# Eleven fetched rows of peer_u per round instead of twelve, and the gates of a group together

### What does this kernel compute?

```python
def blk(xb):                                  # h2 = rms_norm(x)
    ...                                       # top 16 of 128 per half, top 16 of 256 candidates
    idx = jnp.take_along_axis(cidx, j, axis=-1)
    g = jax.nn.softmax(sc, axis=-1)
    ue = u_tab[idx]                           # u_tab, v_tab: (16384, 2048)
    ve = v_tab[idx]
    a = jnp.einsum('td,thkd->thk', xb, ue)
    wgt = g * jax.nn.gelu(a, approximate=False)
    return jnp.einsum('thk,thkd->td', wgt, ve)
```

### Which lines change?

The number of products with fetched rows in a round goes from 12 to 11: each of the six units of a round has two, the last one. The 12 taken from the rounds go to the tail, which has 28 instead of 16. VectorE's rounds are no longer a hardware loop but written out. On TensorE the gates of a group, which stood three steps of k apart (steps 2, 5, 8, 11, and so on through 47), stand together (behind steps 5, 17, 29 and 41 of each half round of 48 steps).

```diff
-TAIL_DOTS = (2, 2, 2, 2, 2, 1, 1, 1, 1, 1, 1)
+TAIL_DOTS = (3, 2, 3, 2, 3, 2, 3, 2, 3, 3, 2)
-DOTS = 12
+DOTS = 11
...
-            def dot(v, i, h2_rows=h2_g):
-
-                j = v * DOTS + i
-                dve.wait_ge(row_loaded[i % NG], v * (16 * DOTS // NG) + 16 * (i // NG + 1))
-                buf = rows[i % NG]
-                V.scalar_tensor_tensor(buf[:, :], buf[:, :], 1.0, h2_rows, ALU.mult, ALU.mult,
-                                       accum_out=dot_g[:, bass.ds(j, 1)]).then_inc(row_taken, 1)
-
-            def some_dot(v, i):
-                dot(v, i, h2_bg if isinstance(v, int) and v * DOTS + i >= SA else h2_g)
+            def dot(j):
+
+                dve.wait_ge(row_loaded[j % NG], 16 * (j // NG + 1))
+                buf = rows[j % NG]
+                V.scalar_tensor_tensor(buf[:, :], buf[:, :], 1.0, h2_g if j < SA else h2_bg, ALU.mult, ALU.mult,
+                                       accum_out=dot_g[:, j:j + 1]).then_inc(row_taken, 1)
...
-                dots = iter(range(DOTS))
+                dots = iter(range(v * DOTS, (v + 1) * DOTS))
                 for b in range(2):
                     for i in range(BU):
                         split(un + (BU * b + i), (BU * b + i + 1) % 2)
-                        some_dot(v, next(dots))
+                        dot(next(dots))
                         next_hot(4 * b + i)
-                        some_dot(v, next(dots))
+                        if BU * b + i < 2 * BU - 1:
+                            dot(next(dots))
                     next_hot(4 * b + 3)
...
-            with dve.Fori(0, SA // DOTS) as v:
-                g_round(v, True)
             dve.wait_ge(h2b_spread, 16 * (BG - 1))
-            for v in range(SA // DOTS, NGB // 2):
+            for v in range(NGB // 2):
                 g_round(v, v < NGB // 2 - 1)
...
-                        at = {3 * x + 2 - KD * i: (lambda x=x, g=gates: g(x)) for x in range(GB) if 0 <= 3 * x + 2 - KD * i < KD}
+                        def four(gq, g=gates):
+
+                            for t in range(4):
+                                g(4 * gq + t)
+
+                        at = {12 * gq + 5 - KD * i: (lambda gq=gq, f=four: f(gq)) for gq in range(4) if 0 <= 12 * gq + 5 - KD * i < KD}
```

More of the change, by code:

```diff
@@ L1454, in weighed_lo @@
                     .then_inc(w_prepped, 1)
-            i = 0
+            i = NGB // 2 * DOTS
             for w in range(U_PV - 13, U_PV + 1):
@@ L1459, in _ @@
                 for _ in range(TAIL_DOTS[w - U_PV + 13] if w < U_PV - 2 else 0):
-                    some_dot(NGB // 2, i)
+                    dot(i)
                     i += 1
@@ L1473, in _ @@
                         weighed_lo(0, h)
-            assert NGB // 2 * DOTS + i == SLOTS
+            assert i == SLOTS
             split(U_PV + 1, 1)
```

### What does the profiler show before the change?

One profiled execution on the slowest core, in us unless ns is written; L12 is line 12 of the kernel. 1 busy time (PEld: TensorE's weight loads), 2 busy tenths in 40 slices (PEclk: granted clock), 3 DMA queues, 4 the chain that ended last, 5 costly groups with the idle time before them and its releaser, 6 DMA issues.

```text
span 3976.7 us, 67084 instructions
## 1 busy us (share of the span) xinstructions
PE 3824.4 (96%) x24995; PEld 3766.2 (95%) x24995; DVE 3051.4 (77%) x3852; ACT 1099.7 (28%) x1126; POOL 1366.4 (34%) x947
## 2 busy tenths in 40 slices
PE   7999999999989998999999999999999999999999
PEld 7989999999989997999999999999999999999999
DVE  6887888778855444486759999998678878888876
ACT  3223323232322112232223333333222222222222
POOL 3333333333334343465542222222123323333320
PEclk9999999999999998999999999999999999999999
DMA  7789888987878998799979999999888989888895
GB/s 281 260 309 326 291 283 293 325 302 267 301 261 302 333 378 293 266 352 341 336 257 381 383 387 380 391 381 390 324 300 346 357 325 341 336 333 340 341 350 189
DMA packets 451683, 1285.16 MB, mean 323 GB/s; under 512 B 34368, under 2 KB 258368, under 8 KB 343360
## 3 DMA queue, kind: packets, MB, share of 16 engines
q1 hardware_dynamic: 372576, 876.99, 61.8%
q0 software_dynamic: 46080, 335.56, 21.4%
q10 hardware_dynamic: 32832, 70.07, 4.6%
HBM read 1070.18 MB, written 345.75 MB: 356 GB/s over the span
## 4 chain that ended last, share of the span: by engine, by line
PE 56%; issue 13%; DVE 11%; DMA 10%; POOL 6%; SPq 2%; ACT 1%; DVEq 1%; ACTq 0%; POOLq 0%
PE ST L1932 19%; PE ST L1843 18%; PE PA L1603 14%; POOL w_lo L654 6%; DVE xg L1111 4%; DMA u_rows<-u_out 4%; DMA w_raw<-w_all 3%; PE ST L1908 2%; DMA rows<-v_rows,v_idx 2%; DVE u_out L1002 1%; DVE w_lo L1407 1%; PE ST L1615 1%; ACT w_hi L709 1%; DVE PA L1502 1%; DVE small L1069 1%
## 5 line engine op out<-in xcount | busy, mean ns | idle before, releaser
L654 POOL TENSOR_TENSOR w_lo<-w_raw,w_hi 128x512 fp32r<-128x512 f32 x612 | 843.1, 1411 | 1181.0 <-ACT w_hi L709 1181.0
L709 ACT ACTIVATE w_hi<-w_raw 128x2048 fp32r<-128x2048 f32 x368 | 703.7, 1913 | 1319.8 <-PE ST L1932 520.6
L1932 PE MATMUL ST<-wt_hi,w_hi 128*128 128x384 f32 x2048 | 686.5, 335 | 10.8 <-DVE w_lo L1407 10.5
L1932 PE MATMUL ST<-wt_lo,w_hi 128*128 128x384 f32 x2048 | 684.9, 334 | 0.0
L1932 PE MATMUL ST<-wt_hi,w_lo 128*128 128x384 f32 x2048 | 684.8, 334 | 0.0
L1407 DVE TENSOR_TENSOR w_lo<-w_raw,w_hi 128x2048 fp32r<-128x2048 f32 x213 | 487.2, 2287 | 160.6 <-ACT w_hi L709 153.3
L682 POOL DMA_INDIRECT rows<-v_rows,v_idx x160 | 324.9, 2031 | 731.8 <-DVE PA L1502 662.7
L1603 PE MATMUL PA<-h_hi,w_hi 128*128 128x272 f32 x2496 | 541.4, 299 | 6.4 <-POOL w_lo L654 6.4
L1603 PE MATMUL PA<-h_hi,w_lo 128*128 128x272 f32 x2496 | 522.0, 291 | 0.0
L1603 PE MATMUL PA<-h_lo,w_hi 128*128 128x272 f32 x2496 | 521.3, 291 | 0.0
L1843 PE MATMUL ST<-h_hi,w_hi 128*128 128x384 f32 x1408 | 508.4, 361 | 2.2 <-ACT h_b L909 1.6
(11 more groups left out here) (272 smaller groups left out, 6268.4 us busy)
## 6 DMA issues: line engine op xcount, KB each, us to landing
w_raw<-w_all SPq DMA_DIRECT2D x368, 1024.0 KB, 7.4
u_in<-w_all SPq DMA_DIRECT2D x128, 1024.0 KB, 8.6
u_rows<-u_out SPq DMA_DIRECT2D x512, 256.0 KB, 7.3
v_rows<-w_all SPq DMA_DIRECT2D x128, 1024.0 KB, 9.7
a_scr<-gb ACTq DMA_DIRECT2D x128, 192.0 KB, 6.7
g_scr<-g_st ACTq DMA_DIRECT2D x24, 1024.0 KB, 11.8
gl_st<-g_scr SPq DMA_DIRECT2D x30, 768.0 KB, 10.3
a_st<-a_scr SPq DMA_DIRECT2D x30, 768.0 KB, 13.0
```

What stands on the lines that cost most here:

```text
L654: ins = pool.tensor_tensor(w_lo[:, slot, cols], raw[:, slot, cols], w_hi[:, slot, cols].bitcast(F32), ALU.subtract)
L709: act.activation(w_hi[:, slot, :], raw[:, slot, :], ACT.Copy).then_inc(hi_ready, 1)
L1932: last = mm(PB[n % 2][:, k, :], a, r_[b][:, c, :], start=(c == 0 and y == 0), stop=(c == GRP - 1 and y == 2))
```

### What were the times without the change?

| what | number |
|---|---|
| time, median of 3 | 3979.33 us |
| profiled execution | 3978.46 us, span 3976.7 us |
| TensorE busy over the span | 3824.4 us (96%) |
| VectorE busy over the span | 3051.4 us (77%) |
| first and last gate (TensorE) | 2075.1 and 2764.5 us |
| last product of peer_u | 2883.4 us |
| nine products without a gate, start to start (2778.97 to 2780.55) | 1.58 us |
| nine products and one gate (2248.07 to 2249.87) | 1.80 us |
| two float32 transposes 128x128 standing together, start to start (2070.82 to 2071.04) | 0.22 us |
| VectorE: one product with a row; the read of its sum | 2.28 to 2.29 us; 0.08 us |
| VectorE: low part of a unit | 2.29 us |
| VectorE's waits for the high part of a unit late in the tail | 1.51 to 6.27 us |

### Faster or slower?

The kernel now needs 0.65% more time.

The changed kernel takes 4008.04 us, the median of 5 runs (3994.86 to 4014.65), against 3979.44 us (3972.38 to 3983.75) for the kernel before on the same chip. The ratio is 1.0065, 95% interval 1.0046 to 1.0084. By this ratio the change costs about 26 us, which puts it at 4005 us, just inside the forecast range; the median of its own runs lies 2 us above that range.

The account below looks back on a forecast made before the run. TensorE was taken to bound loop and tail; transfers make the tail's eleven units 13 to 19 us late, less about 4 us of VectorE's lead: 9 to 15 us of waiting, over 20 at a 4.5 us cadence. Predicted 3993 us, range 3977 to 4006.

Parts of the forecast that it names:

- The loop gives nothing back, since TensorE never waited there: Loop of rounds: one product fewer per round (2.29 + 0.08 us) only widens VectorE's 4 us of slack; no time saved.
- Gates standing together save nothing: TensorE's gates: one alone already costs only 0.22 us; no saving expected, 3 us at most over 384 gates.
- The transposes that the forecast compared them with: TensorE transposes standing together, said to be of the gates' kind and to start every 0.22 us, like a gate alone.
- VectorE's work fits the tail with 1 us to spare, 91.6 us in 92.7: Tail, eleven units: VectorE needs 91.6 us against TensorE's 92.7; it fits only if no row comes late.
- Late rows hold up the low parts, and TensorE with them: Tail: splits stand behind rows in VectorE's order, so TensorE waits for them: 9 to 15 us.
- A unit of the tail takes 9.6 to 10.2 us, 1.2 to 1.7 us too long; 9 to 15 us in all: Tail: moving 2.67 + 1.25 MB per unit at 385 to 410 GB/s exceeds 8.43 us; 13 to 19 us over eleven, less VectorE's lead.
- the lead: Tail: VectorE's head start before the last of the units, about 4 us by its waits for weights' high parts, subtracted from lateness.
- The second estimate: Tail: if a cadence of 4.5 us per row holds for all 28 rows, TensorE waits over 20 us.
- the count of bytes: Tail: a unit with 2.55 rows moves about 2.67 + 1.25 MB, taking 9.6 to 10.2 us at 385 to 410 GB/s.
- The way to the other side: Tail: transfer engines have room, rows come every 3.3 us, gates save 3 us: 3976 us; faster by over 0.3% had 0.05.

### Why was the prediction right in its direction and cause, and too low in size?

A unit is 128 experts of peer_u, for which TensorE needs 8.43 us; its low part is made by VectorE. A row here is one fetch of 128 rows of peer_u, 1 MB, into one of three buffers. The tail is the last 14 units, behind the rounds. The stage is the time from the first to the last product of the 88 units that hold the rounds and the tail.

The main cause of the loss is the fetching of the twelve rows that the change moved from the rounds into the tail. The tail's 28 rows come every 4.3 us where one every 3.3 us is needed, so they come late: VectorE waits for them in order (29.9 us in the tail, 6.9 before), the low part of the next unit stands behind them, and TensorE waits for that (16.3 us, none before). With the rows put back alone the kernel took 3981.15 us (ratio 1.0007); with none of the tail's 28 rows fetched, but all 28 products made, 3975.55 us (0.9987); with all 28 fetched and twelve of the products cut to 16 columns, 4005.24 us (1.0059).

- *The loop gives nothing back, since TensorE never waited there.* Right. TensorE is busy 60.00 us of 60 in the loop before and after, though VectorE has 2.3 us less to do per 60 us. Slack was added to an engine that already had some.
- *Gates standing together save nothing.* Right. Four gates and 36 products took 7.20 us apart and 7.21 us together, and the kernel with only the gates put back took 4002.57 us (ratio 1.0059 against 1.0065 with them grouped). The transposes that the forecast compared them with load 32 columns of weights in the trace, not the 128 of a gate (`128*32` in their lines); the 7.21 us are measured on gates.
- *VectorE's work fits the tail with 1 us to spare, 91.6 us in 92.7.* Right that it fits, too tight in size. The forecast added 2.29 us and a read of 0.08 us, but such products start 2.21 us apart when nothing is waited for (2876.26 and 2878.47 in the trace), and so do low parts and what follows them. At that pace 39 operations are 86 us. With none of the tail's rows fetched the stage took 843.1 us, as before the change (842.7).
- *Late rows hold up the low parts, and TensorE with them.* Right: with no row to wait for, and all of VectorE's products made, the loss was gone (3975.55 us). A single row is hardly slower than before the change (10.0 us from issue to landing, 9.7 before). There are more of them, and each holds one of three buffers for that time. The busy transfer engines are a part of these 10.0 us: with ten 1 MB weight loads left out of the tail, a row landed in 8.1 us and the ratio fell to 1.0027. The Trainium skill says in "DMA: Bandwidth & Descriptors", section "Issuing engines are not separate DMA queues", that transfers started by the sync, scalar and GpSimd engines run on the same 16 DMA engines and interleave; the trace agrees, since weights are issued by the sync engine's queue and rows by GpSimd's, and dropping the one sped up the other.
- *A unit of the tail takes 9.6 to 10.2 us, 1.2 to 1.7 us too long; 9 to 15 us in all.* This is the step that failed, by its size. These are the low parts whose starts bound ten units of the tail (VectorE, kernel after):

```profile
2762.93 2.29 DVE L1407 TENSOR_TENSOR w_lo<-w_raw,w_hi 128x2048 fp32r<-128x2048 f32 x1 [4.73 <-ACT w_hi L709]
...
2874.05 2.29 DVE L1407 TENSOR_TENSOR w_lo<-w_raw,w_hi 128x2048 fp32r<-128x2048 f32 x1
```

That is 11.1 us per unit, 2.7 us too long each and 26.8 us over the ten. The stage grew by 23.9 us, so the lead took about 3, by subtraction. From 2763 to 2874 us the trace has 42.27 MB, 4.23 MB per unit, where the forecast counted 3.92, 2.67 MB of rows and 1.25 MB of weights and results. Left out were the loads of a_st and gl_st for the next stage, eight transfers of 0.39 MB that the tail also issues, in both kernels. The rate was 381 GB/s, just below the assumed 385 to 410. An estimate from these numbers: to fit a unit into 8.43 us the engines would have to move 4.23 MB in it, 502 GB/s, and no fortieth of this stretch shows more than 432.
- The second estimate, carrying the cadence of 4.5 us per row seen in the old tail over to all 28 rows, was named with over 20 us and then weighed less. The measured one is 111.1 us for 26 rows, 4.3 us. Taken literally, 28 rows at 4.5 us are 126 us against 92.7, 29 us too long behind the lead of 4 us; the stage grew by 23.9. It was the nearer guide, as a cadence holds every transfer beside it and the turn of the buffers, which the count of bytes does not.
- The range, 3977 to 4006 us, ended 2 us below the median of the changed kernel's runs, and 1 us above the 4005 us that the ratio gives. The likeliest time, 3993 us, stands for 14 us of loss where 26 were measured. The way to the other side, rows every 3.3 us from engines that had room, did not come about.

In the tail TensorE's granted clock was 0.94 on average from 2787 to 2847 us and 0.91 from there to 2887, after idle times such as 3.91 us. The Trainium skill states in "TensorE: Matmul & The Clock Gate", section "What's actually happening", that the throttled state is the default and activity releases it; the trace agrees, with a product of 0.68 us behind that wait instead of 0.34. The lower clock is no second cause: the chain of work runs through the fetches until 2876 us, and with no row fetched in the tail the granted clock was 1.00 from 2812 to 2860 us.

What stays open: a fourth buffer was not tried, so how much of the 4.3 us per row is the rate of the transfer engines and how much the turn of three buffers is not shown. With ten weight loads left out, TensorE still waited 7.3 us for low parts at 345 GB/s (2787 to 2847 us, against 400 with all loads), which points to the buffers having a part. The kernel with no fetches in the tail was 0.13% faster than the one before (0.9974 to 0.9999), and its trace shows no gain in the stage itself. The kernel with the rows put back showed a 3.7 us wait of TensorE in its one trace and a stage 6 us longer than before; how often the old tail waits a little is not known.

### What carries over to other kernels?

Before moving work between stages, price the stage that receives it in every resource, the transfers as well as the engine: the tail had VectorE time to spare for twelve more products, but its transfer engines already stood at a busy share of 1.01, and each moved row is 1 MB. Where the same operation already runs there, take its measured cadence beside a count of bytes; the count here forgot a stream. Where one engine runs two kinds of work in order, an operation that waits for data delays what stands behind it, even if that was ready, and taking load off an engine that nobody waits for gained nothing here.

### What did the hardware show unexpectedly?

- Product and read of the sum are listed as 2.29 and 0.08 us, but follow each other every 2.21 us: the durations of neighbours overlap, so sums of them overstate a full VectorE by some 6%.
- A few bytes less went with shorter landings in the loop: at 368 instead of 384 GB/s (2247 to 2307 us, one trace each), a row landed in 8.1 us instead of 9.3 and a load of weights in 7.0 instead of 8.6, and TensorE did not gain from it.
- A less busy VectorE did not get its rows sooner: with twelve products cut to 16 columns the median landing was 10.7 us instead of 10.0, no more apart than two kernels with 16 rows in the tail (9.7 and 10.5), and VectorE's waits rose from 29.9 to 49.0 us.
